# The first up units without the shift: x, scale panels, up panel, shift panels

## The edit

x is loaded ahead of every panel, and turned before the first modulation product. The four scale panels come next, then the panel of the first two up units, then the four shift panels. The first two up units (`first_units`) run on the scaled input without the shift, kept in `m_hi` and `m_lo`. The shift panels' products stand behind them on TensorE; then the shift is multiplied with the raw up panel, turned, and added at the two units' outputs (`early_samples`, `early_shifted`). The up panel keeps its slot until then. The input with the shift is split into `u_hi` and `u_lo` for all later units. Late parameters and their transposes come four units later. Cut to its core:

```diff
-ADA_HEAD = (4, 0, 5, 1, 6, 2, 7, 3)
+ADA_HEAD = (4, 5, 6, 7, 0, 1, 2, 3)
...
-EARLY = {name: [(name, 0), (name, 1)] for name in ("qk", "up2")}
+EARLY = {name: [(name, 0), (name, 1)] for name in ("up1", "qk", "up2")}
+FRONT_BANKS = {("ada", 0): 2, ("ada", 1): 3, ("ada", 2): 2, ("ada", 3): 3, ("up1", 2): 2}
+FRONT_SLOT_KEPT = (("ada", 3), ("up1", 2))
...
-                slot = min((s for s in range(SLOTS) if not (kept and s == self.kept_slot)), key=lambda s: panels_in[s][-1] if panels_in[s] else s - SLOTS)
+                first_up = slot_of[panel_at["up1", 0]][0] if (name, q) in FRONT_SLOT_KEPT else None
+                slot = min((s for s in range(SLOTS) if not (kept and s == self.kept_slot) and s != first_up), key=lambda s: panels_in[s][-1] if panels_in[s] else s - SLOTS)
...
+                bank = FRONT_BANKS.get((name, q), bank)
...
 def unit_order():
-    order = [("ada", a) for a in ADA_HEAD]
+    order = [("ada", a) for a in ADA_HEAD[0:4]] + EARLY["up1"] + [("ada", a) for a in ADA_HEAD[4:8]]
     for q in range(2 * KF):
-        order.append(("up1", q))
+        if q > 1:
+            order.append(("up1", q))
         order += [("ada", a) for a in ADA_AFTER_UP.get(q, ())]
...
+            sp_.dma_start(x_rows[:, 0:2, :], io["x_prompt"][0].rearrange("(c p) d -> p c d", p=128)).then_inc(S["x_in"], 16)
+            sp_.dma_start(x_rows[0:64, 2, :], io["x_sample"].rearrange("b t d -> (b t) d")).then_inc(S["x_in"], 16)
...
                 elif left is not None:
                     sp_.wait_ge(unit_done, left.done)
-                if left is not None and (left.name, left.q) in (("qk", 1), ("up2", 1)):
-                    sp_.wait_ge(S["shift_mm"], shift_at(1 if left.name == "qk" else 2, 1))
+                if left is not None and (left.name, left.q) in (("up1", 1), ("qk", 1), ("up2", 1)):
+                    sp_.wait_ge(S["shift_mm"], shift_at(("up1", "qk", "up2").index(left.name), 1))
                 sp_.dma_start(panel_dst(u), panel_source(u)).then_inc(slot_in[u.slot], 16)
...
                 load(u)
-                if (u.name, u.q) == ("ada", ADA_HEAD[0]):
-                    sp_.dma_start(x_rows[:, 0:2, :], io["x_prompt"][0].rearrange("(c p) d -> p c d", p=128)).then_inc(S["x_in"], 16)
-                    sp_.dma_start(x_rows[0:64, 2, :], io["x_sample"].rearrange("b t d -> (b t) d")).then_inc(S["x_in"], 16)
...
-                    ch.link(nc.gpsimd.tensor_tensor(us, us, gain[:, k, 1:NSEQ].unsqueeze(3).to_broadcast([128, 2, SB, ST]), ALU.mult))
-                    nc.gpsimd.tensor_tensor(us, us, mod[:, k, 1:NSEQ].unsqueeze(3).to_broadcast([128, 2, SB, ST]), ALU.add).then_inc(S["us_ready"], 1)
+                    nc.gpsimd.tensor_tensor(us, us, gain[:, k, 1:NSEQ].unsqueeze(3).to_broadcast([128, 2, SB, ST]), ALU.mult).then_inc(S["us_ready"], 1)
+                pool.wait_ge(S["us_ready"], 4)
+                pool.wait_ge(S["u_lo_ready"], 12)
+                pool.wait_ge(S["mod_read"], 8)
+                us = u_t[:, :, TP:T].rearrange("p k (b t) -> p k b t", t=ST)
+                nc.gpsimd.tensor_tensor(us, us, mod[:, 0:KD, 1:NSEQ].unsqueeze(3).to_broadcast([128, KD, SB, ST]), ALU.add).then_inc(S["us_ready"], 1)
...
-            def dense_two(us, norm):
+            def first_units(us):
 
                 for u in us:
                     if u.uses:
                         pe.wait_ge(bank_free[u.bank], u.uses)
                     pe.wait_ge(S["hi_done"], u.split_no + 1)
                     for kc in range(KD):
-                        pe.wait_ge(S["u_hi_ready"], high_at(norm, kc))
-                        mm(bank_of(u), w_hi[u.split_no % 2][:, kc, :], u_hi[:, kc, :], kc == 0, False)
+                        pe.wait_ge(S["u_hi_ready"], FIRST_HIGH_AT[kc])
+                        mm(bank_of(u), w_hi[u.split_no % 2][:, kc, :], m_hi[:, kc, :], kc == 0, False)
                 for kc in range(KD):
-                    pe.wait_ge(S["u_lo_ready"], low_at(norm, kc))
+                    pe.wait_ge(S["u_lo_ready"], FIRST_LOW_AT[kc])
                     for u in us:
-                        mm(bank_of(u), w_hi[u.split_no % 2][:, kc, :], u_lo[:, kc, :], False, False)
+                        mm(bank_of(u), w_hi[u.split_no % 2][:, kc, :], m_lo[:, kc, :], False, False)
                 for u in us:
                     pe.wait_ge(S["lo_done"], u.split_no + 1)
                     for kc in range(KD):
-                        ins = mm(bank_of(u), w_lo[u.split_no % 2][:, kc, :], u_hi[:, kc, :], False, kc == KD - 1)
+                        ins = mm(bank_of(u), w_lo[u.split_no % 2][:, kc, :], m_hi[:, kc, :], False, kc == KD - 1)
...
-            for i, a in enumerate(ADA_HEAD):
-                u = st.at["ada", a]
-                ada(u)
-                if a == ADA_HEAD[0]:
+            for kc in range(KD):
+                turn_x(kc)
+
+            for i, a in enumerate(ADA_HEAD[0:4]):
+                ada(st.at["ada", a])
+                if i == 0:
                     pe.wait_ge(S["packs_in"], 11 * 16)
-                    turn(aux[0][:, 0:104], pk[0:104, 0, :], 104)
-                    turn(aux[0][:, 104:216], pk[0:112, 1, :], 112)
-                    turn(aux[0][:, 216:336], pk[0:120, 2, :], 120).then_inc(S["front_turned"], 1)
+                    pe.wait_ge(S["x_read"], KD)
+                    pe.wait_ge(S["sq_ready"], KD)
+                    turn(aux[1][:, 0:104], pk[0:104, 0, :], 104)
+                    turn(aux[1][:, 104:216], pk[0:112, 1, :], 112)
+                    turn(aux[1][:, 216:336], pk[0:120, 2, :], 120).then_inc(S["front_turned"], 1)
+                    pe.wait_ge(S["sq_summed"], 1)
+                    mm(aux[0][:, 0:T], ones[:, :], sq[:, 0, :], True, False)
+                    for kc in range(4, KD):
+                        ins = mm(aux[0][:, 0:T], ones[:, :], sq[:, kc, :], False, kc == KD - 1)
+                    ins.then_inc(S["sumsq_done"], 1)
+                else:
+                    mod_columns(st.at["ada", ADA_HEAD[i - 1]])
+            mod_columns(st.at["ada", ADA_HEAD[3]])
+            first_units([st.at[name_q] for name_q in EARLY["up1"]])
+            for i, a in enumerate(ADA_HEAD[4:8]):
+                ada(st.at["ada", a])
                 if i > 0:
-                    mod_columns(st.at["ada", ADA_HEAD[i - 1]])
-                if i == 1 or i == 2:
-                    for kc in range(4 * (i - 1), 4 * i):
-                        turn_x(kc)
-                if i == 3:
-                    pe.wait_ge(S["x_read"], KD)
-                    sum_squares_most(0)
-                    sum_squares_last(0)
-            mod_columns(st.at["ada", ADA_HEAD[-1]])
+                    mod_columns(st.at["ada", ADA_HEAD[3 + i]])
+            mod_columns(st.at["ada", ADA_HEAD[7]])
+            pe.wait_ge(S["front_read"], 3)
+            shift_rows(0, 0, st.at["up1", 0])
+
+            def rest_of_front():
+
+                shift_columns(0)
+                pe.wait_ge(S["u_lo_ready"], low_at(0, KD - 1) + 1)
...
-            for u in st.range(("up1", 0), ("up1", 2 * KF - 1)):
+            for u in st.range(("up1", 2), ("up1", 2 * KF - 1)):
                 if u.name == "ada":
                     pending = panel(u, pending)
                 else:
-                    if u.q == 0:
-                        dense_two((u, st.at["up1", 1]), 0)
-                    elif u.q > 1:
-                        dense(u)
+                    if u.q == 2:
+                        pe.wait_ge(S["u_hi_ready"], high_at(0, KD - 1) + 1)
+                    dense(u, inner=rest_of_front if u.q == 2 else None)
...
             def first_norm_high(pair):
                 for kc in range(2 * pair, 2 * pair + 2):
-                    tile_high(0, 0, kc)
+                    act.wait_ge(S["xr_ready"], kc + 1)
+                    copy(m_hi[:, kc, 0:TP], u_t[:, kc, 0:TP]).then_inc(S["u_hi_ready"], 1)
                 k = slice(2 * pair, 2 * pair + 2)
                 act.wait_ge(S["us_ready"], pair + 1)
-                copy(u_hi[:, k, TP:T], u_t[:, k, TP:T]).then_inc(S["u_hi_ready"], 1)
+                copy(m_hi[:, k, TP:T], u_t[:, k, TP:T]).then_inc(S["u_hi_ready"], 1)
+
+            def shifted_high(pair):
+
+                act.wait_ge(S["mod_read"], 4 + pair + 1)
+                for kc in range(2 * pair, 2 * pair + 2):
+                    tile_high(0, 0, kc)
...
+                if n == 0:
+                    nc.scalar.activation(ff_a[:, u.q, 0:TP], banks[u.bank][:, 0:TP], ACT.Silu, bias=shift).then_inc(bank_free[u.bank], 1)
+                    nc.scalar.activation(ff_a[:, u.q, TP:T], ff_a[:, u.q, TP:T], ACT.Silu).then_inc(S["early_put"], 1)
+                    return
...
-            for i, a in enumerate(ADA_HEAD):
-                u = st.at["ada", a]
-                ada_row(u)
+            for kc in range(KD):
+                act.wait_ge(S["x_read"], kc + 1)
+                nc.scalar.activation(sq[:, kc, :], x_t[:, kc, :], ACT.Square).then_inc(S["sq_ready"], 1)
+            load_root()
```

(130 more changed lines are left out.)

## What the kernel has to compute

```python
def _rmsnorm(x, g):
    y = x32 * lax.rsqrt(jnp.mean(x32 * x32, axis=-1, keepdims=True) + EPS)
    return (y * g.astype(jnp.float32)).astype(x.dtype)

def _modulate(xn, shift, scale):
    return xn * (1.0 + scale[:, None, :]) + shift[:, None, :]

def _swiglu(u, w1, w3, w2):
    return (jax.nn.silu(u @ w1) * (u @ w3)) @ w2

def _layer(x, c, st, p):
    ...
    mod = jax.nn.silu(c) @ p['ada_w'] + p['ada_b']
    sh1, sc1, g1, sh2, sc2, g2, sh3, sc3, g3 = jnp.split(mod, N_MOD, axis=-1)
    u = _modulate(_rmsnorm(x, p['norm_ff1']), sh1, sc1)
    x = x + 0.5 * g1[:, None, :] * _swiglu(u, p['ff1_w1'], p['ff1_w3'], p['ff1_w2'])
    ...
```

## Where the time went without the edit

| | before |
|---|---|
| median of 3 runs | 1311.36 us (1311.12 to 1312.31) |
| profiled execution: time, span | 1309.68 us, 1307.8 us |
| TensorE matmul busy | 1259.6 us, 96% of the span |
| VectorE, ScalarE, GpSimd busy | 783.2, 625.5, 216.0 us |
| chain that ended last, share of TensorE | 60% |
| mean DMA rate | 185 GB/s |

### One profiled run, no edit

How to read it: one execution, slowest core, us unless ns; L and a number is a source line. 1 busy time by engine, 2 the same in 40 slices (tenths; PEclk the granted TensorE clock), 3 DMA queues, 4 the chain that set the end, 5 groups by cost and what they waited for, 6 DMA issues and landing times.

```text
span 1307.8 us, 22828 instructions
## 1 busy us (share of the span) xinstructions
PE 1259.6 (96%) x9132; PEld 1154.8 (88%) x9132; DVE 783.2 (60%) x1368; ACT 625.5 (48%) x1102; POOL 216.0 (17%) x393
## 2 busy tenths in 40 slices
PE   5899999999999899999999999999999999999997
PEld 2799999998987777778998888888999989999997
DVE  1644445456875456765378777875576784455433
ACT  3433334334757546645455665554653453333342
POOL 4100000011640321211023322221500210000000
PEclk9899999999989999999999999999999999999998
DMA  9976777775433679885674365474436436564451
GB/s 301 250 245 215 244 253 237 217 201 161 130 97 116 222 247 355 300 280 142 182 207 126 112 206 156 130 219 121 129 109 187 152 119 204 167 188 131 140 149 41
DMA packets 258862, 241.56 MB, mean 185 GB/s; under 512 B 8607, under 2 KB 242479, under 8 KB 258710
## 3 DMA queue, kind: packets, MB, share of 16 engines
q1 hardware_dynamic: 249262, 211.03, 53.1%
q0 software_dynamic: 9024, 28.91, 6.6%
q10 hardware_dynamic: 472, 0.17, 0.1%
HBM read 209.88 MB, written 30.21 MB: 184 GB/s over the span
## 4 chain that ended last, share of the span: by engine, by line
PE 60%; DVE 5%; ACT 4%; issue 2%; POOL 0%; ACTq 0%; DVEq 0%; POOLq 0%
PE bank L907 51%; PE aux L907 6%; PE aux L904 2%; DVE w_lo L2294 2%; DVE arena L2507 1%; ACT w_hi L1685 1%; PE bank L904 1%; ACT arena L1671 0%; ACT kp L1671 0%; DVE arena L2505 0%; ACT kpm L1671 0%; ACT vp L1671 0%; DVE stats L2732 0%; DVE arena L2890 0%; ACT w_hi_rest L1671 0%
## 5 line engine op out<-in xcount | busy, mean ns | idle before, releaser
L2294 DVE TENSOR_TENSOR w_lo<-ring,w_hi 128x1024 fp32r<-128x1024 f32 (+1 forms) x264 | 337.1, 1277 | 392.6 <-ACT w_hi L1685 388.3
L1685 ACT ACTIVATE w_hi<-ring 128x1024 fp32r<-128x1024 f32 (+1 forms) x264 | 289.6, 1097 | 512.6 <-PE bank L907 494.9
L907 PE MATMUL bank<-u_hi,w_hi 128*128 128x320 f32 x1504 | 265.4, 318 | 4.1 <-issue 1.5
L907 PE MATMUL bank<-u_hi,w_lo 128*128 128x320 f32 x1504 | 252.3, 310 | 0.4 <-DVE w_lo L2294 0.4
L907 PE MATMUL bank<-u_lo,w_hi 128*128 128x320 f32 x1504 | 251.3, 310 | 0.0
L907 PEld LDWEIGHTS bank<-u_hi,w_hi 128*128 128x128 f32 x1504 | 230.2, 190 | 20.9 <-issue 14.0
L907 PEld LDWEIGHTS bank<-u_hi,w_lo 128*128 128x128 f32 x1504 | 229.0, 188 | 0.9 <-DVE w_lo L2294 0.9
L907 PEld LDWEIGHTS bank<-u_lo,w_hi 128*128 128x128 f32 x1504 | 229.1, 188 | 0.0
L904 PE MATMUL aux<-ident,arena 128*128 128x128 f32 (+5 forms) x408 | 59.7, 276 | 17.7 <-ACT arena L1774 8.8
L904 PEld LDWEIGHTS aux<-ident,arena 128*128 128x128 f32 (+5 forms) x408 | 44.4, 142 | 28.7 <-issue 13.9
L712 POOL TENSOR_TENSOR arena<-x_t,gain 128x64 f32<-128x64 f32 x16 | 4.8, 297 | 354.5 <-DVE x_t L2366 354.5
(11 more groups left out here) (387 smaller groups left out, 1613.0 us busy)
## 6 DMA issues: line engine op xcount, KB each, us to landing
ring<-in_w_in SPq DMA_DIRECT2D x52, 1024.0 KB, 5.5
ring<-in_ff_w SPq DMA_DIRECT2D x44, 1024.0 KB, 5.5
ring<-in_ada_w SPq DMA_DIRECT2D x36, 1024.0 KB, 7.5
ring<-in_ff_w SPq DMA_DIRECT2D x32, 704.0 KB, 4.7
arena<-in_state_mlstm_C SPq DMA_DIRECT2D x22, 512.0 KB, 6.4
out_s_C<-arena POOLq DMA_DIRECT2D x22, 512.0 KB, 5.9
ring<-in_w_pa SPq DMA_DIRECT2D x8, 1024.0 KB, 8.0
arena<-in_state_ssm SPq DMA_DIRECT2D x32, 256.0 KB, 4.5
```

Source lines behind the costliest of these rows:

```text
L907: return nc.tensor.matmul(dst, lhs, rhs, start=first, stop=last)
L1685: nc.scalar.activation(w_hi[v.split_no % 2][:, 0:v.kc, :], panel_part(v), ACT.Copy).then_inc(S["hi_done"], 1)
L2294: V.tensor_tensor(w_lo[r][:, 0:v.kc, :], panel_part(v), w_hi[r][:, 0:v.kc, :].bitcast(FP32), ALU.subtract)\
```

## Timing with the edit

New time over old: 1.0052, so slower.

| | before | after |
|---|---|---|
| median | 1311.06 us (1310.25 to 1312.31, 6 runs) | 1317.89 us (1314.10 to 1319.87, 6 runs) |
| profiled execution: time, span | 1309.68, 1307.8 us | 1317.24, 1315.5 us |
| first pair of up units starts | 39.90 us | 33.36 us |
| last shift product starts | 34.53 us | 48.88 us |
| third up unit starts | 49.52 us | 54.90 us |

The change made the kernel slower: ratio 1.0052 (95% interval 1.0036 to 1.0068), 6.8 us. The pair of up units did move forward by 6.5 us, and yet everything behind it came later. In the profiles the fourth unit starts 7.5 us later, the first down product 7.7, the end 7.7. From 60 to 232 us TensorE of the changed kernel waits only 0.4 us in all: the loss is made in the first 61 us and carried along.

The account below looks back on a forecast made before the run. TensorE, busy for 96% of the span, was taken to set the end. An earlier third unit (-0.9 us), the lower clock (+1.3) and the shift's added steps (+0.5) summed to +0.9 us: 1312.0 us, range 1307.0 to 1316.0.

Parts of the forecast that it names:

- prediction of no change: Whole kernel: the same time, chance 0.43, against faster 0.25 and slower 0.32; forecast 1312.0 us.
- TensorE sets the end: Whole span: TensorE is busy for 96%; only the third up unit's start (49.52 us) and few microseconds behind can move.
- The fourth shift panel's load waits for the pair's end: Load queue: this panel needs the first shift panel's slot, held until behind the pair; load issued near 37.7 us.
- 5.5 us for a load: Fourth shift panel: its load takes at least 5.5 us, so it lands at 43.2 us.
- 5.4 us of tail: From the fourth shift panel's landing to the third unit: 5.4 us, so that unit starts near 48.6 us.
- The pair starts near 27 us: First two up units: start near 27 us and end near 36.6, after panels landing near 22.5 and 25.5.
- The lower clock costs 1.3 us at the third unit: Third up unit: little TensorE work from 37.7 to 48.6 us may bring the lower clock, taken as 1.3 us.
- the shift at the outputs 0.5: Units 3 and 4: shift product, transposes and the steps adding the shift crowd their splits, taken as 0.5 us.
- the clock's price on the first pair: Kernel before, first pair: high pass of 4.79 us against about 2.5 at full clock; lower clock cost 2.3 us.
- No term for the new order of loads by itself: Front of the kernel: the sum -0.9 + 1.3 + 0.5 holds no separate term for load order.

## Looking back

### Why the prediction of no change was wrong

The kernel was forecast at 1312.0 us (1307 to 1316) and took 1317.89. The main cause of the loss: the first pair of up units was put ahead of the four shift products on TensorE. With the new order of loads alone, and the pair left behind all panels, the kernel took 1309.75 us, the same as before. The fourth shift panel takes the slot of the first, whose product stands behind the pair on TensorE, so its load could be issued only at 43.7 us, behind the pair; the DMA engines moved next to nothing from 36 to 44 us, and the last shift product slipped from 34.53 to 48.88 us. With two of the four shift panels loaded ahead of the up panel and their products put ahead of the pair, the kernel took 1312.80 us, 5.1 us less. From the end of the pair to the last shift product it then took 4.6 us less: 2.6 of the wait for the panel, and 2.0 of the two products' own time behind the pair.

- *TensorE sets the end, so only the start of the third unit and the few microseconds behind it count.* Right. The fourth unit came 7.5 us later and the end 7.7.
- *The fourth shift panel's load waits for the pair's end; 5.5 us for a load, 5.4 us of tail.* Right in mechanism: 5.2 us from issue (43.7) to the product (48.88), and 6.0 us from there to the third unit.
- *The pair starts near 27 us, since the last scale panel lands near 22.5 and the up panel near 25.5.* This step failed, and it holds nearly the whole miss. The pair started at 33.36 us and ended at 42.6, not 36.6; the third unit started at 54.90, not 48.6. Both are 6 us late. The start was read off the arrival of panels, with no term for the norm between them. The panel was in fact there by 25 us (issued at 18.93, 5.5 to land); the norm's chain was not done. In the profile of before that chain could be read, with VectorE busy without a gap from the reciprocal to the pair's start, 9.6 us:

```profile
30.33 2.15 DVE L2312 RECIPROCAL rs<-rs 128x320 f32<-128x320 f32 x1
```

The 5.4 us from the last panel's product (34.53 us) to the pair, which the prediction read as the steps behind that panel, lay inside this time. After, the chain ran from 24.54 to 33.36, 8.8 us. It starts only 5.8 us earlier: x is turned until 17.5 us and the matmuls of the square sum run from 19.41 to 22.7, whatever panels were taken out from ahead of the pair (this part is read from the trace, and no run moved it). With the reciprocal taken over 32 of the 320 columns, 0.35 instead of 2.15 us, and put one step earlier, all loads unchanged, the pair and everything behind it moved up by 1.7 to 1.9 us. The kernel took 1315.81 us, 2.1 less, though the two intervals overlap.
- *The lower clock costs 1.3 us at the third unit, the shift at the outputs 0.5.* Right for the third unit, the sum a little small. From third to fourth unit it took 5.71 us instead of 3.59, 2.1 more. The high pass alone took 2.50 us instead of 1.40, and with TensorE kept busy ahead of it 1.44. But the kernel gained nothing clear from that (1317.31 us). The 2.3 us that the prediction read as the clock's price on the first pair are not all clock: at full clock that high pass still lasted 3.8 us (34.60 to 38.42) with waits for the input's copies in it, against 4.5 in the changed kernel.
- *No term for the new order of loads by itself.* Right: with that order alone the kernel took 1309.75 us, 0.9992 of before (0.9982 to 1.0003).

So the sum was right in form, and one term, the pair's start, was 6.4 us too early. With that term at 33.4 the same sum gives +7.3 us against the +6.8 measured. That it comes so near is in part luck, as its other terms were off both ways: the pair took 9.2 us, not 9.6, the load 5.2, not 5.5, the steps behind it 6.0, not 5.4. Even with two of the shift products ahead of the pair the kernel stayed slower than before (1.0015, 1.0005 to 1.0024). The rows give a reason that no run tested: the pair ended at 43.67 us, and the last two shift products and the summing and splitting of the shift, 7.6 us, still lay behind it and overlapped with none of its work.

Left open: the single times of the changed kernel spread over 5.8 us, those of before over 2.1 in the same comparison, but over 5.0 in a later one of eight runs, so it is not shown that the change widens them. In the kernel with the extra matmuls a panel issued at 60.99 us took 11.1 us to land, and TensorE waited 1.04 us for what hung on it; in the changed kernel the same panel took 6.9 us. Whether the loads, once they have stood still, are just in time there was not tested.

### What to carry to other kernels

Work that is moved forward into a wait delays all that stands behind it on the same engine. Before filling a gap of an in-order engine, ask which buffers the work behind the filler holds, and whether a load waits for one of them. Put the short products that free buffers ahead of the long filler. And the time at which moved work can start is the latest of its inputs, compute chains on the other engines included; read that chain's length in the profile of before, where a late load may hide it.

### What the runs showed of the hardware

- The reciprocal on VectorE took 2.15 us for 320 columns and 0.35 us for 32, 6.25 ns a column ((2.15 - 0.35) / 288), where a copy of 320 columns took 0.49 us. The Trainium skill (VectorE: DVE Perf Modes, First, the fixed hardware budget) says that it is an iterative division with a repeat count of 8. That a column costs several times that of a copy agrees with it; the count itself no run here shows.
- Behind 3.25 us in which TensorE was idle, after 2.87 us more just before, the granted clock read 0.50, which is 1.2 GHz, from 33 to 36 us; with four extra products (eight matmuls, 2.32 us) in that gap it read 1.00, 2.4 GHz. The Trainium skill (TensorE: Matmul & The Clock Gate, Part 1) has these two levels and says that the clock follows how busy the array has lately been; the trace agrees. The means between the levels (0.57, 0.78) are read here as stretches with both.
- Held at full clock, the kernel still was not clearly faster (1317.31 against 1317.89 us): in its profile the fourth unit started 0.8 us earlier, and at 73 us TensorE waited 1.04 us for work that hung on a panel.
